# Routing a mixture of experts in two parts, and the next router's small loads behind the expert weights

## The chip, the cores and the metric

The kernel runs on one core of a Trainium2 chip. The metric is device time in microseconds of one launch. Three runs of the kernel before gave 2423.19, 2425.26 and 2428.99 us. Engines are named as the profile names them: PE (TensorE, with PEld for its weight loads), DVE (VectorE), ACT (ScalarE), POOL (GpSimd) and SP (SyncE, which here only starts DMAs). A small q behind a name (SPq, DVEq) is that engine's own instruction queue.

## What is computed

Four layers in a row, each a token mixer and then a mixture of experts, on 256 tokens of width 1024 in float32. The first two are an RWKV-7 mixer and a dilated attention, the last two are attention layers of a second block. What matters here is the mixture of experts, which is alike in all four:

```
def hierarchical_moe(x, w_rg, b_rg, w_re, b_re, w_g, w_u, w_d):
    g_prob = jax.nn.softmax((xt @ w_rg) + b_rg, axis=-1)
    g_val, g_idx = lax.top_k(g_prob, 1)                        # one group of 4
    e_logit = ((xt @ w_re) + b_re).reshape(n, 4, 8)
    e_logit = jnp.take_along_axis(e_logit, g_idx[:, :, None], axis=1)[:, 0]
    e_prob = jax.nn.softmax(e_logit, axis=-1)
    e_val, e_idx = lax.top_k(e_prob, 2)                        # two experts of its 8
    e_val = e_val / jnp.sum(e_val, axis=-1, keepdims=True)
    ...
    for g in range(4):                                         # 32 experts, 1024 -> 256 -> 1024
        hg = jax.nn.silu(jnp.einsum('nd,edf->nef', xt, w_g[g])) * jnp.einsum('nd,edf->nef', xt, w_u[g])
        y = y + jnp.einsum('nef,efd->nd', hg * comb[:, g, :, None], w_d[g])
```

The weights of the 32 experts are 96 MiB in each layer, and every layer reads all of them.

## The kernel before

The program is a row of blocks. At a block's end all five engines meet in a barrier, and the next block begins when the last of them has arrived. A mixture of experts is three or four such blocks: one that makes the features (k.xT), one that routes, one that computes the experts, and one that takes the sums.

**The stream of weights.** All big weights are units of mostly 1 MiB, listed in the order of their use. `ahead` (L365) lets SP start the loads of the units that a block needs, and of units of later blocks whose place in SBUF comes free in this one. A load into an occupied place waits for the semaphore `units_used` or `second_layers_used`, which PE raises when it has read what was there. The expert stage has 24 places of 1 MiB.

**Routing.** `route_parts` (L1921) builds the pieces, and two blocks use them. `route_phase` (L2131), for the first two layers, has PE compute the logits (L1971), turn the rows back into tokens (L1978), run 14 dummy products in `keep_awake` (L758), compute the ranks of each token within its expert (L1989), and start the sums by copying x into four PSUM banks (L1997, `start_sums`). `gate_route_phase` (L2162), for the last two, has PE run the long projection of a gate (L416) beside the routing. DVE's part is `choose` (L2033): a chain of small instructions, each waiting for the one before, from adding the bias to the logits (L2049) over the first selection (L2057 to L2061) and the gate weights (L2065 to L2084) to what needs the ranks: the key table that says which token goes to which place (L2086 to L2107), the spare places (L2096 to L2101) and the counts of tokens beyond an expert's 32 places (L2109 to L2115).

**Experts.** `experts_phase` (L2211) works through the 32 experts in 11 rounds of three experts and a spare place. In a round DVE builds a 0/1 table (`slots`, L2501) and the same times the gate weights (`gated`, L2503); PE gathers the tokens with it (`take_tokens`, L2324), turns tables (L2339, L2346), computes gate and up products (`first_layer`, L2366), the down product (`second_layer`, L2384) and scatters the results into the sums (L2396). ACT and DVE move PSUM to SBUF between them; L2513 is DVE's half of the gathered tokens. SP's block begins with the next layer's router, `load_router` (L1915 to L1918): ten small loads where the next layer is one of the first two, four where it is one of the last two. Then come one or two columns for the next norm (L2844), then `ahead`, and last the number of tokens beyond the places, which decides whether a fallback runs.

Of the kernel before, what the change touches and what calls it, by code (L numbers as in the profile page):

```python
# [23 lines left out]
P = 128  # L24
# [194 lines left out]
def make_core(nc, ctx, a):  # L219
# [27 lines left out]
    def sem(name):  # L247
# [34 lines left out]
    (k.route_logits, k.route_turned, k.route_ranks, k.route_steps, k.route_exp, k.route_rows, k.route_constants,  # L282
     k.embed_turned, k.embed_ready, k.gates_ready, k.sums_seeded) = (
        Signal(sem(name)) for name in (
            "route_logits", "route_turned", "route_ranks", "route_steps", "route_exponents", "route_rows", "route_constants",
            "embed_turned", "embed_ready", "gates_ready", "sums_seeded"))
# [1634 lines left out]
def route_parts(k, i, logits_at, ranks_at):  # L1921
# [15 lines left out]
    k.xm = c.take(TILES * D).rearrange("p (t s m) -> p t s m", t=TILES, s=K8)  # L1937
    k.moe_end = c.at
    before, ones = (c.take(P) for _ in range(2))
    chosen, rank, gates, over = (v3(c.take(TILES * EX), TILES, EX) for _ in range(4))  # L1940
    peak = c.take(1)
    totals, limit, above, pick, order_ = (c.take(EX) for _ in range(5))
    slots_of, theirs = (v3(c.take(2 * EX), 2, EX) for _ in range(2))
    largest, spare = c.take(ROUNDS), v3(c.take(2 * ROUNDS), 2, ROUNDS)
# [3 lines left out]
    ohg, eg, s4 = (v3(c.take(TILES * N_GROUPS), TILES, N_GROUPS) for _ in range(3))  # L1948
    sel, oh1, oh2, s8, e2 = (v3(c.take(TILES * PER_GROUP), TILES, PER_GROUP) for _ in range(5))
    cols = v3(c.take(8 * TILES), 8, TILES)  # L1950
    m0, mm, pg, m1, m2, ex, w1, w2 = (cols[:, j, :] for j in range(8))
    rw, rb = k.router[:, :, :], k.router_bias[:, :]
# [11 lines left out]

    assert TILES == 2, "each serves for the two slots of an expert too"
# [16 lines left out]
    def ranks(pe):  # L1982
        pe.wait_ge(k.route_steps.sem, k.route_steps.at(3))
# [3 lines left out]
        for n, terms in enumerate((((before, 0),), ((ones, 0), (before, 1)), ((ones, 0), (ones, 1)))):  # L1987
            for m, (w, tile) in enumerate(terms):
                mm_ = pe.matmul(k.ps[:, ranks_at, n * EX:(n + 1) * EX], w, chosen[:, tile], start=(m == 0),  # L1989
                                stop=(m == len(terms) - 1))  # L1990
        mm_.then_inc(k.route_ranks.sem, 1)

    def start_sums(pe):

        pe.wait_ge(k.route_steps.sem, k.route_steps.at(4))
# [13 lines left out]
    def exponents(act):  # L2009
        act.wait_ge(k.route_steps.sem, k.route_steps.at(1))  # L2010
        act.activation(eg, eg, ACT.Exp).then_inc(k.route_exp.sem, 1)
        act.wait_ge(k.route_steps.sem, k.route_steps.at(2))
# [19 lines left out]
    def choose(vec):  # L2032
# [33 lines left out]
        link(vec.reciprocal(pg, pg))  # L2066
        vec.wait_ge(k.route_exp.sem, k.route_exp.at(2))
        link(vec.tensor_scalar(w1, ex, 1.0, None, ADD))
        link(vec.reciprocal(w1, w1))
        link(vec.tensor_tensor(w1, w1, pg, MUL))  # L2070
        link(vec.tensor_tensor(w2, w1, ex, MUL))
        group = ohg.rearrange("p t (g a) -> p t g a", a=1)
# [4 lines left out]
        vec.sem_inc(k.route_steps.sem, 1)  # L2077
        link(vec.tensor_tensor(oh1, oh1, last(w1, PER_GROUP), MUL))
# [6 lines left out]
        vec.wait_ge(k.route_ranks.sem, k.route_ranks.at(1))  # L2085
        link(vec.tensor_copy(rank, v3(k.ps[:, ranks_at, 0:TILES * EX], TILES, EX)))  # L2086
        link(vec.tensor_copy(totals, k.ps[:, ranks_at, TILES * EX:(TILES + 1) * EX]))
        vec.sem_inc(k.route_steps.sem, 1)
        link(vec.tensor_scalar(chosen, chosen, -FAR, FAR, MUL, ADD))
# [41 lines left out]
def route_phase(k, i, end):  # L2131

    r = route_parts(k, i, 0, 4)
    with k.nc.Block() as block:
# [12 lines left out]
        @block.scalar  # L2147
        def _(act):
            r.exponents(act)
            r.move_rows(act)  # L2150
# [1468 lines left out]
```

## Time and profile before

| | us |
|---|---|
| three runs, median | 2425.26 |
| the profiled execution | 2422.5 |
| its span | 2420.8 |
| expert stages begin at (first `slots`, L2501) | 507.6, 1125.0, 1650.2, 2182.6 |
| PE busy over the span | 2212.5 (91%) |
| DVE busy over the span | 876.8 (36%) |
| moved by DMA | 602.05 MB, mean 249 GB/s |

In a timeline a row is a start, a duration, the engine, the line, the operation with what it writes and reads, and how often it stands there in a row; brackets give the idle time before it and what ended it. PE's float32 products stand as two instructions each. In a table by stretches a row gives each engine's busy time in the stretch, the granted clock of PE as a share of 2.4 GHz, the mean busy share of the 16 DMA engines and the GB/s moved.

### The profile page before, as it was taken

The numbers are of one execution on the slowest core, as the hardware profiler recorded it, in microseconds if no ns is written. First come the engines' busy times: TensorE is split into PE (matmuls) and PEld (weight loads), VectorE is DVE, ScalarE is ACT, GpSimd is POOL, SyncE is SP. The second block draws the span as 40 slices with busy tenths as digits, with TensorE's granted clock in tenths as the row PEclk, the third lists the DMA queues.
The fourth block names the chain that finished last, engine by engine and source line by source line (L and its number), as shares of the span: only waits on it lengthen the run. The fifth ranks groups of instructions, "written<-read, shape, count | busy, mean of one in ns | idle before, by whom it ended". The sixth has DMA issues, their size and how long they took to land. (4 is left out here: it accounts for less than half of the span.)

```text
span 2420.8 us, 38035 instructions
## 1 busy us (share of the span) xinstructions
PE 2212.5 (91%) x16241; PEld 1313.2 (54%) x16241; DVE 876.8 (36%) x1736; ACT 404.7 (17%) x729; POOL 22.1 (1%) x114
## 2 busy tenths in 40 slices
PE   5978998889988999998998899989998899899996
PEld 3748888564438668666443455445443455444442
DVE  5877886632114111324221262133111352132112
ACT  1023332010001000321000123121001224021001
POOL 0000000000000000000000000000000000000000
PEclk8989998799999999999999999999999899999998
DMA  9900000899996665126999633466999433567996
GB/s 377 357 1 3 3 3 23 334 365 420 420 418 238 220 225 192 70 80 277 421 421 419 209 122 122 184 256 266 422 421 412 140 124 120 195 275 301 421 421 250
DMA packets 139912, 602.05 MB, mean 249 GB/s; under 512 B 34840, under 2 KB 37976, under 8 KB 84960
## 3 DMA queue, kind: packets, MB, share of 16 engines
q1 hardware_dynamic: 126912, 591.66, 62.2%
q10 hardware_dynamic: 12576, 7.89, 1.2%
q8 instruction: 135, 2.21, 0.4%
q14 instruction: 33, 0.27, 0.0%
q0 software_dynamic: 256, 0.02, 0.0%
HBM read 598.46 MB, written 1.05 MB: 248 GB/s over the span
## 5 line engine op out<-in xcount | busy, mean ns | idle before, releaser
L2366 PE MATMUL ps<-store 128*32 128x512 f32 (+1 forms) x2816 | 322.9, 612 | 32.7 <-DMA store<-in_moe_w_up 17.4
L3125 PE MATMUL ps<-store,x_features 128*128 128x512 f32 x704 | 321.3, 600 | 4.8 <-PEq L2948 2.5
L416 PE MATMUL ps<-store 128*128 128x512 f32 x480 | 215.1, 609 | 10.9 <-PEq L767 7.9
L2366 PEld LDWEIGHTS ps<-store 128*32 128x32 f32 x2816 | 89.9, 112 | 235.1 <-issue 231.9
L3125 PEld LDWEIGHTS ps<-store,x_features 128*128 128x128 f32 x704 | 127.7, 191 | 136.6 <-issue 134.4
L2324 PEld LDWEIGHTS ps<-store 128*128 128x128 f32 x1408 | 162.9, 192 | 35.1 <-issue 24.7
L2324 PE MATMUL ps<-store 128*128 128x128 f32 x1408 | 165.7, 275 | 8.9 <-DVE store L2501 7.1
L448 PE MATMUL ps<-x_features,store 128*128 128x256 f32 x768 | 166.8, 379 | 0.9 <-PEq L767 0.9
L2384 PE MATMUL ps<-store 128*32 128x512 f32 (+1 forms) x1408 | 159.5, 593 | 4.2 <-issue 2.3
L416 PEld LDWEIGHTS ps<-store 128*128 128x128 f32 x480 | 93.1, 196 | 128.6 <-issue 128.5
L2396 PE MATMUL ps<-store 128*128 128x512 f32 x352 | 159.1, 594 | 0.0
L448 PEld LDWEIGHTS ps<-x_features,store 128*128 128x128 f32 x768 | 145.8, 190 | 22.9 <-issue 3.3
L2548 DVE TENSOR_TENSOR store<-ps,store 128x256 f32<-128x256 f32 x44 | 18.7, 425 | 348.4 <-ACT store L2466 348.4
L416 PE MATMUL ps<-store,x_features 128*128 128x512 f32 x320 | 144.7, 611 | 0.0
L2384 PEld LDWEIGHTS ps<-store 128*32 128x32 f32 x1408 | 44.0, 110 | 111.1 <-issue 110.8
L416 PEld LDWEIGHTS ps<-store,x_features 128*128 128x128 f32 x320 | 62.2, 196 | 77.5 <-issue 77.3
L2513 DVE COPY store<-ps 128x512 f32<-128x512 f32 x44 | 30.5, 692 | 198.3 <-PE ps L2324 198.0
L2396 PEld LDWEIGHTS ps<-store 128*128 128x128 f32 x352 | 63.3, 189 | 69.5 <-issue 67.9
L2466 ACT ACTIVATE store<-ps 128x256 f32<-128x256 f32 x44 | 16.9, 385 | 423.2 <-PE ps L2366 423.2
L2445 ACT ACTIVATE store<-ps 128x512 f32<-128x512 f32 x44 | 26.3, 597 | 318.5 <-PE ps L2324 318.5
L466 DVE SCALAR_TENSOR_TENSOR gate_rows<-store,condition,gate_rows 128x1024 f32<-128x1024 f32 x49 | 62.9, 1285 | 16.3 <-DMA store<-in_ada_w 11.9
L1339 PE MATMUL ps<-store 64*64 64x64 f32 x1536 | 56.3, 226 | 10.0 <-DVEq L1752 9.6
(431 smaller groups left out, 2319.7 us busy)
## 6 DMA issues: line engine op xcount, KB each, us to landing
store<-in_moe_w_gate SPq DMA_DIRECT2D x64, 1024.0 KB, 17.0
store<-in_moe_w_up SPq DMA_DIRECT2D x64, 1024.0 KB, 18.7
store<-in_moe_w_down SPq DMA_DIRECT2D x64, 1024.0 KB, 21.6
store<-in_w_exp_gate SPq DMA_DIRECT2D x64, 1024.0 KB, 14.9
store<-in_w_exp_up SPq DMA_DIRECT2D x64, 1024.0 KB, 16.9
store<-in_w_exp_down SPq DMA_DIRECT2D x64, 1024.0 KB, 18.2
store<-in_ada_w SPq DMA_DIRECT2D x48, 1024.0 KB, 13.9
store<-in_w_in SPq DMA_DIRECT2D x40, 1024.0 KB, 5.0
```

What stands on the lines that cost most here:

```text
L416: mm = pe.matmul(k.ps[:, set_ * 4 + tile * 2 + h, 0:n], xT[:, s, tile * P:(tile + 1) * P], w[:, kk, c0:c0 + n], start=(s == 0), stop=(s == ...
L448: mm = pe.matmul(k.ps[:, set_ * 4 + m // 2, (m % 2) * T:(m % 2 + 1) * T], w[:, kk, m * P:(m + 1) * P], xT[:, s, :], start=(s == 0 and m % ...
L466: link(vec.scalar_tensor_tensor(out=acc, in0=w[:, kk], scalar=k.cond[:, s:s + 1], in1=acc, op0=MUL, op1=ADD))
L1339: mm = pe.matmul(k.ps[half(cp), bank_, o * CH:(o + 1) * CH], lhsT(half(cp), o), rhs(half(cp), o), start=first and o == 0, stop=True, skip_ ...
L2324: mm = pe.matmul(k.ps[:, 4 + s // 4, (s % 4) * P:(s % 4 + 1) * P], k.xm[:, tile, s], slots[:, tile].rearrange("p w n -> p (w n)"), start=( ...
L2366: mm = pe.matmul(v3(k.ps[w * CAP:(w + 1) * CAP, 6, :], 2, F), xe[:, q % 2, s, w], both[:, :, s * F:(s + 1) * F], start=(s == 0), stop=(s = ...
L2384: mm = pe.matmul(k.ps[w * CAP:(w + 1) * CAP, 4 + h, :], hidT[:, q % 2, r, w * CAP:(w + 1) * CAP], both[:, r, h * HALF:(h + 1) * HALF], sta ...
L2396: pe.matmul(k.ps[:, 2 * tile + h, :], gatedT[:, q % 4, tile * P:(tile + 1) * P], out[:, h * HALF:(h + 1) * HALF], start=False, stop=True, ...
L2445: act.activation(xe[:, q % 2, 0:4].rearrange("p s w n -> p (s w n)"), k.ps[:, 4, :], ACT.Copy).then_inc(k.taken_act.sem, 1)
L2513: vec.tensor_copy(xe[:, q % 2, 4:8].rearrange("p s w n -> p (s w n)"), k.ps[:, 5, :]).then_inc(k.taken_vec.sem, 1)
L2548: vec.tensor_tensor(hid, k.ps[:, 6, F:2 * F], silu_out, MUL).then_inc(k.hidden_ready.sem, 1)
L3125: mm = pe.matmul(k.ps[:, 2 * (j % 2) + tile, :], x, row[:, 0:HALF], start=(s_ == 0), stop=(s_ == K8 - 1))
```

## The change

It has three parts.

1. **Routing is cut in two.** In `choose` the table of chosen experts is made right after the selection, PE's ranks follow, and the block ends with the key table. The gate weights (`weigh`), the spare places (`lend`) and the counts (`exceed`) move into the expert block: `weigh`, with `lend` at its head, between DVE's first `slots` and its first `gated`; `exceed` behind DVE's first two moves. Three copies of PSUM are gone, as the ranks stay in bank 7. In the first two layers PE's order becomes logits, rows, `start_sums`, ranks, 11 dummy products.
2. **Spare places read early.** PE reads the spare places of round 0 before it turns `gated`, behind a wait for the new semaphore `route_spare`.
3. **Small loads behind.** In the expert block `load_router` moves from SP's first place to behind `ahead`.

```
--- before.py
+++ after.py
@@ def route_phase
         def _(pe):
             r.logits(pe)
             r.turn_rows(pe)
-            keep_awake(k, pe, 3, 14)
+            r.start_sums(pe)
             r.ranks(pe)
-            r.start_sums(pe)
+            keep_awake(k, pe, 6, 11)
@@ def choose
         first_best(e2, m2, oh2, s8, PER_GROUP)
-        link(vec.tensor_tensor(ex, m2, m1, SUB))
-        vec.sem_inc(k.route_steps.sem, 1)
-
-        vec.wait_ge(k.route_exp.sem, k.route_exp.at(1))
-        link(vec.tensor_reduce(pg, eg, X, ADD))
...
         link(vec.tensor_tensor(s8, oh1, oh2, ADD))
         for tile in range(TILES):
             link(vec.tensor_tensor(v3(chosen[:, tile, 0:EXPERTS], N_GROUPS, PER_GROUP), group[:, tile].to_broadcast([P, N_GROUPS, PER_GROUP]),
                                    s8[:, tile:tile + 1].to_broadcast([P, N_GROUPS, PER_GROUP]), MUL))
         vec.sem_inc(k.route_steps.sem, 1)
+        link(vec.tensor_tensor(ex, m2, m1, SUB))
+        vec.sem_inc(k.route_steps.sem, 1)
+        link(vec.tensor_scalar(far, chosen, -FAR, FAR, MUL, ADD))
+
+        key, spare_key = k.key[:, :, :, 1:WIDE], k.key[:, :, :, 0]
+        vec.wait_ge(k.route_ranks.sem, k.route_ranks.at(1))
+        link(vec.tensor_tensor(key, by_round(rank), by_round(far), ADD))
+        link(vec.scalar_tensor_tensor(out=above, in0=totals, scalar=float(WIDE), in1=order_, op0=MUL, op1=ADD))
+        link(vec.tensor_reduce(largest, by_round(above), X, MAX))
+        link(vec.tensor_tensor(by_round(pick), by_round(above),
+                               largest.rearrange("p (q a) -> p q a", a=1).to_broadcast([P, ROUNDS, WIDE - 1]), ALU.is_equal))
+        link(vec.tensor_tensor(by_round(other), key, by_round(each(pick)), MUL))
+        link(vec.tensor_reduce(spare_key, by_round(other), X, ADD))
+        link(vec.tensor_scalar(spare_key, spare_key, float(CAP), None, SUB))
+
+    def weigh(vec):
+
+        link = lambda ins: k.vec_chain.link(vec, ins)
+        lend(vec)
+        vec.wait_ge(k.route_exp.sem, k.route_exp.at(2))
...
@@ def experts_phase
-            load_router(k, sp, i + 1)
             load_columns(k, sp, norm_columns(k, i))
             ahead(k, sp, n0 + 3 * EXPERTS)
+            load_router(k, sp, i + 1)
             overflow(sp, general)
...
             take_tokens(0)
+            pe.wait_ge(k.route_spare.sem, k.route_spare.at(1))
+            spare_homes(0)
             turn(-1, False, True)
             first_layer(0)
...
                 vec.tensor_tensor(slots, ids, column(k.key, q), ALU.is_equal).then_inc(k.slots_built.sem, 1)
+                if between is not None:
+                    between(vec)
                 wait_pair(vec, k.slots_built, q)
...
-            build(0)
+            build(0, r.weigh)
             take_tokens(0)
             move_gated(0)
+            r.exceed(vec)
             build(1)
```

SP's queue at the end of the first layer's expert block, before: the last two units of the next stage, then the read of the count (L2267).

```order
L361 DMA store<-in_ada_w 128x2x1024 [waits second_layers_used]
L361 DMA store<-in_at_w_qkv 128x2x1024 [waits second_layers_used] x2
L2267 TENSOR_LOAD store
L2267 ISA x2
L2268 COMPARE_AND_BRANCH
```

The same place in the changed kernel; the pair of `in_moe_router_e` and its bias stands four times in all.

```order
L362 DMA store<-in_ada_w 128x2x1024 [waits second_layers_used]
L362 DMA store<-in_at_w_qkv 128x2x1024 [waits second_layers_used] x2
L1919 DMA router<-in_moe_router_g 128x8x4
L1919 DMA router_bias<-in_moe_router_g_b 128x4
L1919 DMA router<-in_moe_router_e 128x8x8
L1919 DMA router_bias<-in_moe_router_e_b 128x8
...
L2287 TENSOR_LOAD store
L2287 ISA x2
```

Ten loads have come between the last unit and the read of the count, and none of them waits for a semaphore.

PE's queue in the routing block of the first two layers, before: 14 dummy products (L758), then the ranks, then the sums, then the block's end.

```order
L1978 MATMUL ps<-identity,x_features 128x128 x16
L758 MATMUL ps<-identity 128x128 x14
L1989 MATMUL ps<-store 128x33 [waits route_rows,route_constants,route_steps]
L1989 MATMUL ps<-store 128x33 x4
L1997 MATMUL ps<-x_tokens,identity 128x512 [waits route_steps]
L1997 MATMUL ps<-x_tokens,identity 128x512 x3
L2134 UNCONDITIONAL_BRANCH
```

The same place in the changed kernel.

```order
L1988 MATMUL ps<-identity,x_features 128x128 x16
L2007 MATMUL ps<-x_tokens,identity 128x512 [waits route_steps]
L2007 MATMUL ps<-x_tokens,identity 128x512 x3
L1999 MATMUL ps<-store 128x33 [waits route_rows,route_constants,route_steps]
L1999 MATMUL ps<-store 128x33 x4
L759 MATMUL ps<-identity 128x128 x11
L2155 UNCONDITIONAL_BRANCH
```

The sums stand before the ranks now, and the dummy products last.

## Rows read from the trace of the kernel before

**Rows 1.** PE's waits for DMA in the first expert stage: total, times, longest.

```profile
PE ps L2366 <- DMA store<-in_moe_w_up: 9.1, 3, 5.1
```

**Rows 2.** A stretch at the first expert stage's start (last number: GB/s of DMA).

```profile
512.00:514.00 2.00, 1.28 (x14) 0.43 (x16) 1.75 (x4) 0.08 (x1) 0.00 (x0) 1.00 1.03 238
```

**Rows 3.** Timeline of the same place: SP's loads and PE's first gate and up products.

```profile
512.87 7.07 PE L2366 MATMUL ps<-store 128*32 x64 [0.72 <-issue]
...
518.00 0.66 SPq L1918 DMA_DIRECT2D router_bias<-in_moe_router_e_b  x1
...
520.00 0.33 SPq L361 DMA_DIRECT2D store<-in_moe_w_gate  x1
```

**Rows 4.** Timeline of the first layer's routing, and its first `slots` and moves.

```profile
496.46 3.39 PE L758 MATMUL ps<-identity 128*128 128x128 f32 x28
...
500.17 1.27 PE L1989 MATMUL ps<-store 128*128 128x33 f32 x10 [0.32 <-ACT store L2007]
...
501.56 0.23 DVE L2086 COPY store<-ps 128x66 f32<-128x66 f32 x1
...
502.12 3.70 PE L1997 MATMUL ps<-x_tokens,identity 128*128 128x512 f32 x8 [0.68 <-DVEq L2088]
...
506.86 0.23 DVE L2115 TENSOR_TENSOR store<-store 128x64 f32<-128x64 f32 x1
...
507.61 0.43 DVE L2501 TENSOR_TENSOR store<-places,store 128x256 f32<-128x256 f32 x1 [0.52 <-PEq L2134]
...
511.97 0.69 DVE L2513 COPY store<-ps 128x512 f32<-128x512 f32 x1 [3.47 <-PE ps L2324]
```

**Rows 5.** Timeline of the third layer: its first `slots`.

```profile
1650.18 0.43 DVE L2501 TENSOR_TENSOR store<-places,store 128x256 f32<-128x256 f32 x1 [5.53 <-PEq L2167]
```

**Rows 6.** Timeline of the first expert block's end, and three stretches behind it.

```profile
723.80 4.71 SPq L361 DMA_DIRECT2D store<-in_at_w_qkv  x2
724.19 0.27 PE L2433 MATMUL ps<-identity 128*128 128x128 f32 x1
...
730.18 1.22 DVE L2588 COPY x_tokens<-ps 128x1024 f32<-128x1024 f32 x1 [8.71 <-PEq L2272]
...
728.00:740.00 12.00, 8.07 (x57) 8.11 (x58) 5.48 (x10) 2.56 (x4) 0.00 (x0) 0.72 1.03 409
...
728.50:744.00 15.50, 11.19 (x76) 10.88 (x77) 8.44 (x16) 4.45 (x7) 0.45 (x1) 0.78 0.93 369
...
760.00:800.00 40.00, 40.00 (x182) 34.28 (x181) 4.61 (x4) 3.75 (x2) 0.00 (x0) 1.00 0.63 222
```

**Rows 7.** Timeline of the first router's ten loads, and a stretch in it.

```profile
102.83 10.59 SPq L1918 DMA_DIRECT2D router_bias<-in_moe_router_g_b  x1
...
114.14 2.95 SPq L1918 DMA_DIRECT2D router_bias<-in_moe_router_e_b  x1
...
120.31 0.66 SPq L1918 DMA_DIRECT2D router_bias<-in_moe_router_e_b  x1
...
114.00:116.00 2.00, 2.00 (x6) 0.81 (x6) 1.79 (x9) 0.00 (x0) 0.00 (x0) 1.00 1.07 263
```

**Rows 8.** Timeline of the second and third expert blocks' ends, and stretches behind them.

```profile
1333.57 0.91 SPq L361 DMA_DIRECT2D store<-in_w_in  x1
...
1343.03 1.23 DVE L2588 COPY x_tokens<-ps 128x1024 f32<-128x1024 f32 x1 [3.51 <-PEq L2272]
...
1864.27 2.53 SPq L361 DMA_DIRECT2D store<-in_w_in  x1
...
1872.41 1.22 DVE L3002 TENSOR_REDUCE statistics<-ps 128x1 f32<-128x1024 f32 x1 [3.63 <-PEq L2272]
...
1336.00:1338.00 2.00, 2.00 (x24) 0.65 (x20) 0.69 (x1) 0.00 (x0) 0.00 (x0) 1.00 1.05 390
...
1334.50:1348.00 13.50, 8.00 (x43) 2.51 (x41) 5.40 (x9) 2.51 (x3) 0.00 (x0) 0.95 0.96 357
...
1866.80:1880.00 13.20, 5.06 (x22) 1.80 (x15) 5.67 (x9) 6.26 (x10) 0.00 (x0) 0.84 0.91 341
```

More of the change, by code:

```diff
@@ L1937, in route_parts @@
     k.xm = c.take(TILES * D).rearrange("p (t s m) -> p t s m", t=TILES, s=K8)
+    k.out = c.take(D)
+    o = Carver(k.out, D)
+    gates, over = (v3(o.take(TILES * EX), TILES, EX) for _ in range(2))
+    peak = o.take(1)
+    limit, pick = (o.take(EX) for _ in range(2))
+    slots_of, theirs = (v3(o.take(2 * EX), 2, EX) for _ in range(2))
+    spare = v3(o.take(2 * ROUNDS), 2, ROUNDS)
+    ohg, eg = (v3(o.take(TILES * N_GROUPS), TILES, N_GROUPS) for _ in range(2))
+    oh1, oh2 = (v3(o.take(TILES * PER_GROUP), TILES, PER_GROUP) for _ in range(2))
+    cols = v3(o.take(8 * TILES), 8, TILES)
     k.moe_end = c.at
     before, ones = (c.take(P) for _ in range(2))
[L1940 to L1944, printed above, removed]
+    chosen, far = (v3(c.take(TILES * EX), TILES, EX) for _ in range(2))
+    above, order_ = (c.take(EX) for _ in range(2))
+    largest = c.take(ROUNDS)
     other = v3(c.take(TILES * EX), TILES, EX)
@@ L2084, in choose, with lend @@
         link(vec.tensor_copy(k.gate[:, :, :, 1:WIDE], by_round(gates)))
[L2085 to L2089, printed above, removed]
-        link(vec.scalar_tensor_tensor(out=above, in0=totals, scalar=float(WIDE), in1=order_, op0=MUL, op1=ADD))
-        link(vec.tensor_reduce(largest, by_round(above), X, MAX))
-        link(vec.tensor_tensor(by_round(pick), by_round(above),
-                               largest.rearrange("p (q a) -> p q a", a=1).to_broadcast([P, ROUNDS, WIDE - 1]), ALU.is_equal))
+        link(vec.tensor_tensor(over, gates, each(pick), MUL))
+        link(vec.tensor_reduce(k.gate[:, :, :, 0], by_round(over), X, ADD))
+    def lend(vec):
+        link = lambda ins: k.vec_chain.link(vec, ins)
         vec.wait_ge(k.route_constants.sem, k.route_constants.at(2))
@@ L2125, in route_parts @@
     r = Core()
-    r.logits, r.turn_rows, r.ranks, r.start_sums, r.copy_rows, r.move_rows = logits, turn_rows, ranks, start_sums, copy_rows, move_rows
+    r.logits, r.turn_rows, r.ranks, r.start_sums, r.copy_rows = logits, turn_rows, ranks, start_sums, copy_rows
     r.exponents, r.constants, r.choose, r.close = exponents, constants, choose, close
+    r.weigh, r.lend, r.exceed = weigh, lend, exceed
     return r
 def route_phase(k, i, end):
-    r = route_parts(k, i, 0, 4)
+    r = route_parts(k, i, 0)
     with k.nc.Block() as block:
@@ L2225, in experts_phase @@
     hidT = c.take(2 * 2 * P).rearrange("p (b r n) -> p b r n", b=2, r=2)
-    out = c.take(D)
+    out = k.out
     xe = c.take(2 * K8 * P).rearrange("p (b s w n) -> p b s w n", b=2, s=K8, w=WIDE)
@@ L2352, in _, with spare_homes @@
             spare = {}
+            def spare_homes(q):
+                spare[q] = [pe.value_load(k.spare[0:1, z, q:q + 1], min_val=0, max_val=BESIDE.stop - 2 + z) for z in range(2)]
             def first_layer(q):
-                spare[q] = [pe.value_load(k.spare[0:1, z, q:q + 1], min_val=0, max_val=BESIDE.stop - 2 + z) for z in range(2)]
+                if q:
+                    spare_homes(q)
                 taken_out(q)
@@ L2579, in experts_phase @@
     k.turned.close(ROUNDS + 1)
+    r.close()
 def moe_sums_phase(k):
```

73 lines of the change are left out of this document (37 added, 36 removed).

## The prediction

> **What bounds the kernel now.** The page first: PE is busy 91% of the span, and the chain that ended last says nothing of the places in question, so the change has to be read stage by stage. In an expert stage two things run against each other. PE waits for weights in the first one three times, 9.1 us in all [rows 1], so there the stage's end follows DMA: what moves the start of the stream moves the end. I therefore looked in the stretches for the place where DMA is not full. A full queue moves some 409 GB/s [rows 6], and 512 to 514 has only 238 [rows 2], so it ran dry near 512 + 2 x 238 / 409 = 513.2. The timeline says what ended the gap. SP had finished the router's ten loads at 518.66 and started the next weights only at 520.00, when PE's first gate and up products ended (512.87 + 7.07 = 519.94) and gave three places back [rows 3]. So the small loads at the head of SP's queue cost nothing there: the gap is closed by PE. The third view is the end of an expert block, where the loads go. PE ends at 724.46, SP's last unit has been started at 728.51, and DVE begins the next block at 730.18 [rows 6], 1.67 us behind SP: SP is already the last to reach that barrier, held by a queue of transfers that takes a unit every 2.36 us. At the ends of the second and third block SP is done 8.55 and 5.61 us before DVE begins [rows 8], or 6.9 and 3.9 us early with that 1.67 taken off. The fourth layer loads no router.
>
> **Part 1, routing, first two layers.** Before, DVE's chain ends the block: from the copy of the ranks at 501.56 to 507.09 stand 22 instructions, 0.25 us each, and `slots` begins at 507.61 [rows 4]. After, seven stand behind the ranks. PE: it is free for the sums at 496.5, where the dummy products began; a little of the rows' work is still in it then, so the sums (3.70) end at 500.4, the ranks (1.27) at 501.6, 11 dummy products as 22 instructions at 3.39 / 28 = 0.121 end at 504.3 [rows 4]. What the ranks wait for is there: ACT's copy of the rows released them at 500.17 and now stands ahead of the second exponent, so it is earlier. DVE: 501.7 + 7 x 0.25 = 503.5. PE is last, and from the last arrival to `slots` there are 0.5 us (507.61 - 507.09), so `slots` begins at 504.8 instead of 507.6: 2.8 us earlier. The sums may run partly at PE's lower clock there, which takes up to 0.3 of it.
>
> Against that stands what `weigh` and `lend` add between `slots` and DVE's half of the gathered tokens. They are 15 instructions at 0.20 to 0.28, 3.6 us; with `slots` (0.46) and `gated` (0.45) DVE is free for the copy 4.5 us after `slots` began. Before, the copy began 511.97 - 507.61 = 4.36 behind it, waiting for PE [rows 4]. So the cover, PE's gather, nearly holds: 0.13 us are lost, and if the chain were a fifth slower, 0.9. PE's early read of the spare places lies beside the same gather; the idle 0.72 before its first product [rows 3] is the most it can give, and since DVE's copy ends 0.2 before that product, I take nothing. `exceed` lies beside 7 us of products. Net 2.35 to 2.65 a layer, say 2.5. As the gap of DMA is closed by that first product, the whole stream shifts with it: **-5.0** for two layers.
>
> **Part 1, last two layers.** DVE sat idle 5.53 us before `slots` [rows 5], since PE's gate projection ends that block. Shorter `choose` gives nothing there, the 0.13 stays: **+0.3** for two, up to +1.0.
>
> **Part 3, the loads.** Three queues are touched: SP's, the barrier at its end, and the ring of transfers. At the front they gave no time back (above). At the end of the first expert block ten loads come behind the last unit, with the queue full. No row shows that, but one shows the same ten loads behind a full queue: the first router's. There the second load was held for 10.59 us and the fourth for 2.95, and the tenth was started at 120.97. DMA ran dry at 114 + 2 x 263 / 409 = 115.3 [rows 7]. So the ten end **5.7 us after the queue runs dry**; in rows 2 and 3 it is 518.66 - 513.2 = 5.5. The small loads let SP go on only when nearly all in front of them has moved. At the first block's end the queue holds, from 728.5 on, 15.5 x 369 = 5720 KB, which at 409 GB/s lasts 14.0 us [rows 6]: dry at 742.5, the tenth load started 5.6 later at 748.1, DVE's next block at 749.8 instead of 730.18: **+19.5**. The next stage can't give it back: PE is busy 40.00 of 40.00 us in it, with DMA at 222 GB/s [rows 6].
>
> At the second block's end there are four loads. The queue moves 13.5 x 357 = 4820 KB, 524 of it a row that ACT loads, so it is dry 4296 / 390 = 11.0 us after 1334.5, at 1345.5. The fourth load of rows 7 ended at 117.09, 1.8 behind dry, and these four end between 0 and 1.8 behind it. With 1.5, near the row: 1347.0, and the next block at 1348.7 instead of 1343.03: **+5.7** (0 if the loads aren't held). Third block: 13.2 x 341 = 4501 KB less 1049 of ACT's is 8.9 us, dry at 1875.7, the next block at 1878.9 instead of 1872.41 [rows 8]: **+6.4** (0 to 6.7).
>
> The Trainium skill speaks against this. Its page "DMA: Bandwidth & Descriptors" (section "Anatomy of one DMA — SWDGE (gpsimd) path") calls descriptor generation a small, variable cost and says that a lot of descriptors can be emitted before the incremental cost shows up. By that rule the loads would be as cheap as when nothing is ahead of them; it is the second rival below, and rows 7 disagree with it: 10.59 us for one start.
>
> **The sum.** -5.0 + 0.3 + 19.5 + 5.7 + 6.4 = +26.9 on the profiled 2422.5, so 2449.4. The median of the runs is 2.8 above that execution, so I forecast **2452**.
>
> **The rivals.**
> 1. *The loads hold SP at the first block's end only.* There PE had long been done; in the other two SP is 6.9 and 3.9 us early, and if `in_w_in`'s transfers leave the ring more room, four loads go in beside PE's last products. For it: 4.3 MB were in flight there against 5.7 MB, in other pieces. Against: SP's last unit at the third block's end took 2.53 us, so that queue was full too. It gives 2425.3 + 14.8 = 2440.
> 2. *Starting a small load is cheap.* In rows 7 the six behind the fourth took 120.97 - 117.09 = 3.9, 0.65 each. Then ten cost 6.5 us at the first block's end, four cost 2.6 and hide in SP's slack: +6.5 - 4.7 = +1.8, 2427. Against it: rows 7.
> 3. *Faster: the barrier isn't held by SP.* If the 5.7 us between PE's end and 730.18 are not SP's, loads behind the last unit delay nothing, and the routing's gain stays: -4.7 with PE's dummy products last, -6.6 if these don't hold the block and DVE's 503.5 does (3.4 less 0.13 for each of two layers, less the 0.3 that the last two lose), 2418.7. It decides from the point where SP's last start lies more than 1.7 us before the next block. Against it: in rows 6 the 1.67 behind SP fits the read of the count and the barrier, against 0.52 behind DVE's own end in rows 4, where no count is read.
> 4. *The change doesn't cut the routing:* the ranks would come later than 501.6, since the sums now stand ahead of them. Each us there costs a us of the 2.5; gone altogether, the time is 2457.
>
> **How the numbers follow.** Forecast 0.72 (with rival 4 in it as its upper end, 2457 to 2459), rival 1 0.14, rival 2 0.09, rival 3 0.05. The range takes in rival 1 and the upper end: 2440 to 2459, which leaves out 0.14 for the two last rivals and a little above. A measurement of this kernel tells about 0.2% (4.9 us) from no change. Slower by more: 0.86. Within: rival 2 and half of rival 3, 0.11. Faster: 0.03.
>
> **What would show it.** In the changed kernel's timeline: ten small loads behind the last `in_at_w_qkv`, one of them held some 10 us, the next block's first DVE instruction near 747 (749.8 less 2.5) and PE idle some 22 us there, against 7.5 before; idle gaps of PE 6 us longer at the second and third block's ends; `slots` of the first layer near 504.8; DMA's gap at the expert stage 2.5 us shorter. I would be wrong if the small loads' starts took 0.7 us each at the block's end, or if the next block began before SP's last start.

## The result, and the profile after

| | before | after |
|---|---|---|
| median of runs taken side by side | 2426.85 (4 runs) | 2452.43 (4 runs) |
| the profiled execution | 2422.5 | 2451.45 |
| its span | 2420.8 | 2449.7 |
| first `slots` of the four layers | 507.6, 1125.0, 1650.2, 2182.6 | 505.9, 1139.8, 1672.5, 2211.6 |

The ratio is 1.0113, 95% interval 1.0094 to 1.0132: slower. The ratio stands for 27 us, the two medians lie 25.6 apart, and the forecast was 2452.

SP's queue at the end of the first expert block of the changed kernel comes first (timeline: start, duration, engine, line, operation, count; brackets give the idle time before and its releaser), with the engines that wait for it. It answers to [rows 6].

```profile
721.87 4.89 SPq L362 DMA_DIRECT2D store<-in_at_w_qkv  x2
726.81 2.37 SPq L1919 DMA_DIRECT2D router<-in_moe_router_g  x1
729.22 9.54 SPq L1919 DMA_DIRECT2D router_bias<-in_moe_router_g_b  x1
738.80 0.55 SPq L1919 DMA_DIRECT2D router<-in_moe_router_e  x1
739.40 3.30 SPq L1919 DMA_DIRECT2D router_bias<-in_moe_router_e_b  x1
742.75 0.55 SPq L1919 DMA_DIRECT2D router<-in_moe_router_e  x1
...
745.93 0.65 SPq L1919 DMA_DIRECT2D router_bias<-in_moe_router_e_b  x1
...
722.05 0.27 PE L2462 MATMUL ps<-identity 128*128 128x128 f32 x1
...
748.25 1.23 DVE L2621 COPY x_tokens<-ps 128x1024 f32<-128x1024 f32 x1 [28.91 <-PEq L2292]
...
750.00 1.41 PE L759 MATMUL ps<-identity 128*128 128x128 f32 x5 [27.67 <-PEq L2618]
```

PE has ended at 722.32 and SP starts its last small load at 745.93; the next block's first DVE instruction stands 1.67 us behind the end of that start (746.58), the same 1.67 as before. One start is held 9.54 us: it is the one behind the first load of 1024 pieces (`in_moe_router_g`, 8 pieces of 16 bytes for each of 128 partitions). DVE's idle time is put down to PE's queue, but PE had been done for 26 us: it had only arrived at the barrier. The stretches of the same place show the queue running dry (last number GB/s).

```profile
738.00:740.00 2.00, 0.00 (x0) 0.00 (x0) 0.00 (x0) 0.00 (x0) 0.00 (x0) 0.50 0.91 309
740.00:742.00 2.00, 0.00 (x0) 0.00 (x0) 0.00 (x0) 0.00 (x0) 0.00 (x0) 0.50 0.68 177
742.00:744.00 2.00, 0.00 (x0) 0.00 (x0) 0.00 (x0) 0.00 (x0) 0.00 (x0) 0.50 0.24 21
```

By the prediction's own reckoning the queue is dry at 740 + 2 x 177 / 409 = 740.9, and the tenth load has been started 5.7 us later. Next, the second and the third end in the changed kernel, which answer to [rows 8], and the stretch in which the queue runs dry at the second.

```profile
1353.97 5.14 SPq L1919 DMA_DIRECT2D router_bias<-in_b_route_group  x1
...
1359.76 2.81 SPq L1919 DMA_DIRECT2D router_bias<-in_b_route_expert  x1
...
1363.67 1.22 DVE L2621 COPY x_tokens<-ps 128x1024 f32<-128x1024 f32 x1 [10.49 <-PEq L2292]
...
1891.91 5.17 SPq L1919 DMA_DIRECT2D router_bias<-in_b_route_group  x1
...
1897.72 2.78 SPq L1919 DMA_DIRECT2D router_bias<-in_b_route_expert  x1
...
1901.69 1.23 DVE L3035 TENSOR_REDUCE statistics<-ps 128x1 f32<-128x1024 f32 x1 [10.78 <-PEq L2292]
...
1360.00:1362.00 2.00, 0.00 (x0) 0.00 (x0) 0.00 (x0) 0.00 (x0) 0.00 (x0) 0.50 0.84 206
```

DVE idles 10.5 and 10.8 us there, against 3.51 and 3.63 before [rows 8]. Last, the first layer's routing and start, which answers to [rows 3, 4].

```profile
498.45 3.60 PE L2007 MATMUL ps<-x_tokens,identity 128*128 128x512 f32 x8
501.89 1.20 PE L1999 MATMUL ps<-store 128*128 128x33 f32 x10
502.92 2.70 PE L759 MATMUL ps<-identity 128*128 128x128 f32 x22
...
504.83 0.19 DVE L2091 TENSOR_SCALAR store<-store 128x22 f32<-128x22 f32 x1
505.92 0.42 DVE L2530 TENSOR_TENSOR store<-places,store 128x256 f32<-128x256 f32 x1 [0.90 <-PEq L2155]
...
509.87 0.43 DVE L2534 TENSOR_TENSOR store<-store 128x256 f32<-128x256 f32 x1
510.28 0.69 DVE L2544 COPY store<-ps 128x512 f32<-128x512 f32 x1
...
511.18 1.06 PE L2393 MATMUL ps<-store 128*32 x8 [0.38 <-DVE store L2544]
...
518.31 0.33 SPq L362 DMA_DIRECT2D store<-in_moe_w_gate  x1
```

The sums, the ranks and the dummy products stand as drawn up; DVE's chain ends 0.60 before PE's, which ends at 505.62, and `slots` follows 0.30 behind that.

**Where the 28.9 us between the two spans went**, from marks in the two timelines. *Route* is from the bias add at the head of DVE's chain to `slots`, *stage* from there to the start of PE's last product of the expert block (0.27 us long), *end* from there to the next block's first DVE instruction. Where a text below says that a block begins so many us behind PE, it is this *end*.

| change, us | layer 1 | layer 2 | layer 3 | layer 4 |
|---|---|---|---|---|
| route | -3.62 | -2.64 | 0 | 0 |
| stage | -0.45 | -1.12 | -0.22 | -0.07 |
| end | +20.21 | +6.97 | +7.16 | 0 |
| ahead of the bias add, from the block end before it | +1.93 | -0.65 | +1.70 | -0.26 |

No instruction in the stretches of the last row was changed. They differ from kernel to kernel all the same: the first layer's bias add stands between 492.2 and 497.9 us in the twelve kernels of this document. Two runs below show one source of such differences.

### The profile page after: what moved, and what is told of

The parts are those of the page before. It is cut to its first block and busy times, and to the rows that moved or that the text cites. A ratio compares the mean times of both kernels' runs of the same rounds, so it can differ in the third digit from the quotient of the medians.

```text
span 2449.7 us, 38003 instructions
## 1 busy us (share of the span) xinstructions
PE 2214.3 (90%) x16229; PEld 1314.6 (54%) x16229; DVE 873.7 (36%) x1720; ACT 404.8 (17%) x729; POOL 22.0 (1%) x114
## 3 DMA queue, kind: packets, MB, share of 16 engines
q8 instruction: 135, 2.21, 0.4%
```

## Experiments

All medians stand beside runs of the kernel before on the same chip. Two kernels, `e5_late_spare` and `e6_sums_last`, were run once each, so only their rows are read, and not their times.

### Which part costs, and which pays: a square of loads and routing

**Loads at the head again, routing new** (`e1_front`). In `experts_phase` of the changed kernel:

```
+            load_router(k, sp, i + 1)
             load_columns(k, sp, norm_columns(k, i))
             ahead(k, sp, n0 + 3 * EXPERTS)
-            load_router(k, sp, i + 1)
```

> The changed kernel with the small loads back at the head of SP's queue (part 3 undone, parts 1 and 2 kept). Theory (the loads at the blocks' ends are the whole loss): the next block after the first, second and third expert stage begins again about 6.0, 0.8 and 0.9 us after PE's end instead of 26.2, 7.8 and 8.1, some 32 us in all. But the first stage now begins early enough for the ten loads in front to count: they end 5.5 us after the queue has run dry, near 518.7 on the old clock, while PE's first products end near 516.3, so the first weights start 2.4 us later than in the changed kernel. Together near 2420, 6 us under the kernel before. Rival (part 3 was needed for part 1 to give anything): the stream of the first stage is held by the loads altogether and the time is 2424 or more.

Measured: 2420.98 against 2422.61, ratio 0.9991 (0.9976 to 1.0006). The time is the one expected, but 6 us under the kernel before was expected too, and this can't be told from no change. The three ends are as before (the first 6.0 us behind PE, the others 0.8 and 0.9). The routing gain stays in the second layer, but is lost in the first one. SP's last small load and first weights there:

```profile
520.03 0.66 SPq L1919 DMA_DIRECT2D router_bias<-in_moe_router_e_b  x1
520.73 0.43 SPq L362 DMA_DIRECT2D store<-in_moe_w_gate  x1
```

The first gate and up products of that kernel end at 511.15 + 7.07 = 518.2, and the weights start at 520.73, 2.5 us later, as expected. The stage loses more than that, 4.1 us: PE's waits for `in_moe_w_up` in it are 12.1 us against 8.5. From bias add to PE's last product the first layer takes 231.24 us, 230.80 before, 226.73 with the loads behind.

**Loads behind, routing old** (`e2_behind_only`): the kernel before, with the third part alone.

> The kernel before with part 3 alone. Theory: nothing is won at the front, where PE's first products close the gap at 520.0, and the three ends cost what they did in the changed kernel: next block near 749.8 instead of 730.2, about 6 and 6.5 us more at the second and third end, 2458 to 2460 in all. Rival (the front was worth something too): PE's first wait for weights near 662 shrinks and the time is under 2455.

Measured: 2460.27, ratio 1.0146 (1.0113 to 1.0179). The ends are 26.2, 7.8 and 8.1 us behind PE, as in the changed kernel (26.2, 7.8, 8.1). All of the loss is the third part's.

**Loads in quiet blocks, routing new** (`e9_quiet_full`). No expert block loads a router. The second layer's ten loads go to the block of the dilated attention, in which SP had nothing to do, the four of the last two layers to the head of the joint projection.

```
@@ def experts_phase
-            load_router(k, sp, i + 1)
@@ def dilated_phase
+        @block.sync
+        def _(sp):
+            load_router(k, sp, 1)
@@ def second_front_phase
+            load_router(k, sp, DEPTH + i)
             ahead(k, sp, end)
```

> As e8_quiet, but with SP running ahead in the first expert block as in both kernels. What the long queue alone costs there: theory, the next block again begins 6.0 us behind PE's last product instead of 0.8, since SP's last start of a big unit is held, and the next stage gives nothing back: e8_quiet + 5.2, that is 2414. Rival (the units fetched ahead are worth their wait): the next stage is 3 to 5 us shorter with them than in e8_quiet, and the two kernels are equal within 2 us.

Measured: 2415.20 against 2423.29, ratio 0.9974 (0.9958 to 0.9989), faster, with the whole interval under 1. The third end is back to 0.9 us, the second to 0.8, the first to 6.4.

**Loads in quiet blocks, routing old** (`e12_quiet_old_route`), the fourth corner.

> The kernel before with its router loads moved away from the expert blocks as in e9_quiet_full (before the dilated attention, and at the head of the joint projections), and nothing of parts 1 and 2. It completes a square of four: routing old or new, loads at the head of SP's queue or in a quiet block. Theory (with the old routing the gap of DMA is closed by PE's first products, so the loads at the head cost nothing; with the new routing they do): from bias add to PE's last product of the first layer's experts 230.8 us as in the kernel before, with the first weights started some 7.1 us behind its first product, the same median as before within 2 us, while e9_quiet_full was 6 to 8 us below it. Rival (the loads at the head cost by themselves and the routing gives nothing): 227 us from bias add to PE's last product as with e9_quiet_full, and a time of 2416 to 2418.

Measured: 2422.10 against 2424.72, ratio 0.9990 (0.9978 to 1.0002), which can't be told from no change; its first layer takes 230.54 us from bias add to PE's last product. The two rows that show why are PE's first products and SP's first weights of this kernel.

```profile
512.96 7.07 PE L2365 MATMUL ps<-store 128*32 x64 [0.72 <-issue]
...
520.09 0.33 SPq L361 DMA_DIRECT2D store<-in_moe_w_gate  x1
```

The products begin at 512.96, so the weights start 7.13 us behind them. Before it was 520.00 - 512.87 = 7.13 too, with ten loads at the head [rows 3]. With the old routing the loads at the head are free and PE closes the gap, as the prediction said. By its time only the corner with the new routing and quiet loads differs from the kernel before; these rows tell all four apart. With the new routing that is no longer so: the gap is closed by whichever comes last, and in `e1_front` it was the small loads. Neither "behind" nor "at the head" was the place for them.

### What holds SP: the place, the queue in front, or the pieces

**A short queue in front** (`e4_short_queue`). In the first expert block SP starts only this block's units (`issue` up to `n0 + 3 * EXPERTS` in place of `ahead`), then the ten loads.

> The changed kernel, loads behind, but in the first expert block SP starts no units of the next stage, so that the ten small loads stand behind a queue that drains about 10 us earlier. Theory (the loads are held until the queue in front of them is dry, plus 5.6 us): the hold ends near 715, the tenth load starts near 720, before PE's end, so the next block begins under 1 us behind PE; the other two ends stay as they are; 2426 to 2428 in all. Rival (ten small loads take some 20 us of SP wherever they stand, or the units left for the next block come too late for PE): the next block begins 5 us or more behind PE, or PE waits for weights in the next stage, 2435 or more.

Measured: 2423.25, ratio 1.0001 (0.9989 to 1.0014). SP's queue and the stretches of that place:

```profile
691.99 1.36 SPq L1919 DMA_DIRECT2D router<-in_moe_router_g  x1
693.39 12.39 SPq L1919 DMA_DIRECT2D router_bias<-in_moe_router_g_b  x1
...
712.60 0.66 SPq L1919 DMA_DIRECT2D router_bias<-in_moe_router_e_b  x1
...
705.00:710.00 5.00, 5.00 (x37) 1.73 (x30) 2.09 (x4) 0.00 (x0) 0.00 (x0) 1.00 0.63 168
```

The hold is longer still, 12.39 us, but it lies beside PE's products: dry at 705 + 5 x 168 / 419 = 707.0 (419 is the rate of the stretch before), tenth load started by 713.26, 6.2 us later, and PE's last product begins at 719.39. The next block begins 0.80 us behind it. The tenth start was expected near 720 and the time at 2426 to 2428; the queue ran dry earlier than reckoned, and the time is 3 us lower. So the hold costs only what stands behind PE's end. The second and third end still cost 7 us each, which takes back what this gave.

**Another queue** (`e3_act_queue`). ACT starts the loads in the changed kernel, one in each of its rounds 1 to 10:

```
+                if q and i + 1 < 2 * DEPTH:
+                    for dst, src in router_loads(k, i + 1)[q - 1:q]:
+                        act.dma_start(dst, src).then_inc(k.router_landed.sem, 16)
```

> The changed kernel with the small loads started by ACT, one in each round of the expert stage, none by SP. Theory (what holds a start is the ring of its own queue, full of 1 MiB units on SP's side, empty on ACT's): each of ACT's starts takes 0.5 to 0.7 us, no block's end waits for SP beyond the 6 us at the first, and the time is 2418 to 2419, 1 to 2 us under the variant with the loads in front. Rival (the 16 DMA engines are shared, so small loads are held behind the big ones whoever starts them): ACT's starts take up to 10 us, its moves come late, and the time is over 2425.

Measured: 2426.70, ratio 1.0010 (0.9994 to 1.0025), a miss by 8 us. The time is the rival's, but not for the rival's reason. Two of ACT's starts, the second with SP's starts around it:

```profile
539.86 0.57 ACTq L2505 DMA_DIRECT2D router<-in_moe_router_g  x1
...
596.25 2.21 SPq L362 DMA_DIRECT2D store<-in_moe_w_gate  x1
597.94 0.35 ACTq L2505 DMA_DIRECT2D router_bias<-in_moe_router_e_b  x1
598.50 2.21 SPq L362 DMA_DIRECT2D store<-in_moe_w_up  x1
```

No start of ACT is held: they take 0.33 to 0.59 us, the second here while SP's take 2.21 behind their full queue. But ACT's stand 14 to 25 us apart; ten in a row on its queue were not tried. The first end takes 6.8 us, the others 0.8 and 0.9. But the loads now run inside the stages that DMA bounds: from `slots` to PE's last product the first three stages take 219.6, 219.3 and 223.1 us, against 216.1, 216.1 and 221.1 with the loads behind. These 3.5, 3.2 and 2.0 us are what the forecast left out. PE's waits for `in_moe_w_up` in the first one are 10.9 us against 8.5. The page "DMA: Bandwidth & Descriptors" of the Trainium skill (section "Issuing engines are not separate DMA queues") says that starting DMAs from several engines saves only the sequencer's time, since the transfers interleave on the same engines. The 3.5 us agree. It calls that time usually small beside the DMA itself; here one start of SP was held 9.54 us, and taking the small loads off SP made this end 26.2 - 6.8 = 19.4 us shorter.

**Fewer pieces** (`e10_whole_rows`). Each router weight is laid down as it lies in DRAM, so that a load is 128 pieces, one for each partition, and the logits take two products for one:

```
-        small.append((rw[:, :, 0:N_GROUPS], a["moe_router_g"][i].rearrange("(p k) g -> p k g", k=K8)))
+        small.append((flat[:, 0:32], a["moe_router_g"][i].rearrange("(p k) g -> p (k g)", k=K8)))
...
-            small.append((rw[:, :, at:at + PER_GROUP], a["moe_router_e"][i, g].rearrange("(p k) e -> p k e", k=K8)))
+            small.append((flat[:, 32 + 64 * g:96 + 64 * g], a["moe_router_e"][i, g].rearrange("(p k) e -> p (k e)", k=K8)))
```

The logits of this kernel are not the reference's, so tokens go to other experts; apart from the logits as many products and loads run.

> The changed kernel, loads behind the weights as there, but each router weight is laid down in SBUF as it lies in DRAM, so that a load is 128 pieces of 128 to 1024 bytes instead of 1024 pieces of 16 or 32 (1024 of 128 in the last two layers). The logits then take two products for one: 3.8 us become up to 7.5 in each of four layers. Theory A (the number of pieces is what holds SP): no start behind the full queue takes over 2.5 us, the ten are started some 12 us after PE's last product and not 24, and the next block begins 8 to 14 us behind it instead of 26; at the second and third end 1 to 4 instead of 7.8 and 8.1. Time 2452 - 15 - 5 - 5 + 15 = 2442, and 2427 if the added products hide. Theory B (any load behind a full queue is held until it is nearly dry): one start of 9 to 10 us again, the ends stay 26, 7.8 and 8.1, time 2452 to 2467.

Measured: SP at the first end.

```profile
728.89 2.36 SPq L1919 DMA_DIRECT2D router<-in_moe_router_g  x1
731.29 1.08 SPq L1919 DMA_DIRECT2D router_bias<-in_moe_router_g_b  x1
732.41 0.43 SPq L1919 DMA_DIRECT2D router<-in_moe_router_e  x1
732.88 3.15 SPq L1919 DMA_DIRECT2D router_bias<-in_moe_router_e_b  x1
...
741.86 0.43 SPq L1919 DMA_DIRECT2D router_bias<-in_moe_router_e_b  x1
```

The start that took 9.54 us takes 1.08, and none is over 3.15 (theory A said 2.5). The next block begins 19.7 us behind PE instead of 26.2, and at the second and third end 0.9 and 1.5 us instead of 7.8 and 8.1. So the pieces are what made a small load hold SP for so long, and four loads without them hide in SP's slack, as the prediction's second rival had it. At the first end theory A holds only in part: ten in a row still take 13.4 us and the next block was expected 8 to 14 us behind PE. By its stretch from 742 to 744 (189 GB/s) this queue runs dry at 742 + 2 x 189 / 409 = 742.9, and the tenth start ends at 742.28: with few pieces the ten are started while the queue drains, and with many they end 5.7 us behind its end. The time, 2460.63, is no verdict on either theory: the doubled logits made each of the three stretches from a block's end to the next bias add 6 to 9 us longer, more than the 3.7 expected.

The three ends allow an estimate of what is counted. At the first end a unit is 256 pieces (128x2 of 4 KB) and its start takes 2.36 us. If a start waits until as many pieces have gone as the load before it has, 1024 pieces are four such units, 9.4 us (9.54 measured), and 128 pieces are half a unit, 1.2 us (1.08 to 1.23 measured in five starts of this kernel, though one took 3.15 behind one of 0.43). At the second and third end the units of `in_w_in` are 512 pieces of 2 KB and take some 2.6 us, so 1024 pieces are 5.2 us; measured were 5.14 and 5.17. With the short queue the units ahead are 128 pieces each, 1024 would be eight of them, and the queue was nearly dry before that. The same rows also fit "until the queue is nearly dry", and no run was made to part the two.

### The two other parts

**Spare places read late** (`e5_late_spare`). `spare_homes(0)` and its wait stand behind `turn(-1, ...)` again, the rest as in the changed kernel.

> The changed kernel with its second part undone: PE reads the spare places of round 0 after it has turned the gated table. Theory (the read lies beside PE's wait for DVE's copy): from the first slots to the first gate and up product 5.26 us in each layer as in the changed kernel, within 0.1. Rival (the read stands on the path): 0.3 to 0.7 us more in each layer, 2 us in the time.

Measured, PE's turn of the gated table and its first gate and up product in the first layer:

```profile
513.19 0.44 PE L2368 MATMUL ps<-identity,store 128*128 128x128 f32 x2
515.26 1.06 PE L2393 MATMUL ps<-store 128*32 x8 [1.63 <-issue]
```

`slots` began at 508.76, so the product comes 6.50 us behind it, and 6.3 in the other three layers, against 5.26: the rival was right, and by more than it said. Where the read follows the turn, 1.63 us of issue stand between PE's last work and the product (1.39 to 1.42 in the other layers). In the kernel before it followed the turn too, for 0.72 [rows 3]; there the gated table was built by 508.49 and the turn began at 511.77, so PE's queue could pass the turn's wait early. The first part makes that table late (509.87 in the rows of after, 3.95 behind `slots`), and then a read behind the turn can't begin until it is there. That this is the reason for 1.63 against 0.72 is a reading of these rows; no run shows when the read itself began. The second part buys nothing; it keeps the first from costing 1.0 us or more a layer.

**PE's order of before in the routing block** (`e6_sums_last`: 14 dummy products, ranks, sums):

> The changed kernel with PE's order of before in the routing block of the first two layers: 14 dummy products, ranks, sums, instead of sums, ranks, 11 dummy products. Theory (DVE's seven instructions behind the ranks and PE's end set slots; with the sums last PE ends 0.6 to 1.1 us later): from bias add to slots 11.2 to 11.7 us in the first layer against 10.6 in the changed kernel, 14.2 before, and as much more in the second. Rival (the order is of no account, DVE's chain sets it): 10.6 in both.

Measured: 11.29 us from bias add to `slots` in the first layer, against 10.60 changed and 14.22 before. In the second it took 11.48, against 11.58 changed and 10.6 to 11.0 in seven other kernels with the changed order, so of the second layer this says little. In the first layer eight kernels with the changed order took 10.6 to 11.0, so the order is worth 0.3 to 0.7 us of the first layer's 3.6, by one profile, and the cut of DVE's chain the most of it.

### A version that beats both

In `e8_quiet` the loads stand in quiet blocks as above, and the first expert block has the short queue:

```
-            ahead(k, sp, n0 + 3 * EXPERTS)
-            load_router(k, sp, i + 1)
+            if i == 0:
+                issue(k, sp, n0 + 3 * EXPERTS)
+            else:
+                ahead(k, sp, n0 + 3 * EXPERTS)
```

> The changed kernel with no router load in any expert block: the second layer's ten loads open the block of the dilated attention, where SP has nothing to do and DMA is idle, and the four loads of the third and fourth layer open the block of the joint projection. In the first expert block SP starts only the units of this block (the short queue of e4_short_queue). Theory (the time was lost only because small loads with many pieces stand behind a full queue at a barrier): each next block begins 0.8 to 1.1 us behind PE's last product at all four ends, the routing keeps its 3.6 and 2.6 us, and the time is that of e4_short_queue less 7.0 for each of the second and third end: 2423.3 - 14.0 = 2409, with 4 us either way for the stretches between, which changed by that much from kernel to kernel. Rival (the loads cost wherever they stand: the small loads delay the units of the projection behind them, or the ten loads the dilated attention): the gain of 7 at each end comes back as 3 to 7 us in those blocks, and the time is 2416 to 2423, no better than before.

Measured: 2410.48 against 2423.29, ratio 0.9947 (0.9931 to 0.9963). The units fetched ahead at that place saved nothing that shows: from the next block's start to the second layer's bias add it takes 376.4 us without them, 380.6 in `e9_quiet_full` with them, and 377.4 in `e3_act_queue` and `e12_quiet_old_route`, which fetch them too. Against `e9_quiet_full` the medians differ by 4.7, near the 5.2 expected, but that is partly luck: in the profiles the end is 5.6 us shorter and that stretch 4.2, while the stretch ahead of the third bias add is 4.3 longer. The first end in this kernel, and then in the one with the long queue (PE's last product, and the next block's first one):

```profile
721.66 0.27 PE L2464 MATMUL ps<-identity 128*128 128x128 f32 x1
724.21 2.02 PE L759 MATMUL ps<-identity 128*128 128x128 f32 x16 [2.28 <-PEq L2620]
```

```profile
721.59 0.27 PE L2461 MATMUL ps<-identity 128*128 128x128 f32 x1
729.72 1.62 PE L759 MATMUL ps<-identity 128*128 128x128 f32 x6 [7.86 <-PEq L2617]
```

The 8 us from PE's last product and the 8 behind them, first with the short and then with the long queue (the third number from the end is the granted clock):

```profile
721.66:729.66 8.00, 5.40 (x45) 4.97 (x44) 5.44 (x9) 2.51 (x3) 0.00 (x0) 1.00 0.56 196
729.66:737.66 8.00, 7.11 (x46) 6.48 (x45) 5.33 (x12) 1.94 (x4) 0.45 (x1) 1.00 1.02 412
```

```profile
721.59:729.59 8.00, 0.27 (x2) 0.00 (x0) 1.23 (x1) 1.02 (x1) 0.00 (x0) 0.81 1.03 408
729.59:737.59 8.00, 7.87 (x55) 7.90 (x56) 4.22 (x8) 1.49 (x2) 0.00 (x0) 0.76 1.03 409
```

After 2.28 us without work PE keeps its full 2.4 GHz. After 7.86 us it comes back at the lower level, 1.2 GHz: a mean of 0.76 over 8 us is 3.84 us at half the clock, so the full clock is back at 733.4, 3.7 us into the block's work.

## Why the prediction was right

**The mechanism held, step by step.** SP was the last to reach the barrier, and at the first end the next block stands 1.67 us behind its last start in both kernels. The ten loads end 5.7 us after the queue runs dry, as forecast from [rows 7] and [rows 3]. The end cost +20.21 against +19.5 forecast. The loads alone (`e2_behind_only`) give the three ends to 0.1 us. PE's idle time there is 27.67 us; the "some 22" of the prediction does not follow from its own terms, 7.5 + 19.5 = 27. The first rival (only the first end held) falls with the 10.5 and 10.8 us of DVE's idle time; the third (the barrier isn't held by SP) with the 1.67. (Its 6.6 us need 3.6 for each layer, 507.6 - 504.0, where 3.4 is written; nothing rests on it.)

**That the median met 2452 within 0.5 us is partly luck.** In the profiles the time grew by 28.9 us, and 26.9 were forecast. The layers' routing and stages gave 8.1 us where 4.7 were forecast, the three ends cost 34.3 where 31.6 were, and the stretches between added 2.7 that had no term.

**The second rival** was a rule of the Trainium skill, page "DMA: Bandwidth & Descriptors", section "Anatomy of one DMA — SWDGE (gpsimd) path", that many descriptors can be emitted before their cost shows up. That section is on starts by GpSimd, and these are SP's, so it never was a rule for them. Taken as one, the trace disagrees behind a full queue: 9.54 us for one start, 1.08 with the router weights in 128 pieces. On an empty queue the same ten starts of `e12_quiet_old_route` take 0.55 to 0.70 each, and there the trace agrees.

**Second and third end**: +6.97 and +7.16 against +5.7 and +6.4. The term mis-sized most is the time at which the queue runs dry. At the second end it was forecast 3.3 us behind PE's last product, and is 1360 + 2 x 206 / 390 = 1361.1, 5.2 behind it; at the third it was forecast 4.2 behind and is 5.2 behind too. Why it runs dry later stays open. The 1.5 us from dry to the end of the fourth start were right (1362.57; 1.7 at the third end). The 1.67 us from SP's last start to the next block, taken over from the first end, are only 1.10 and 1.19 here (1363.67 - 1362.57, 1901.69 - 1900.50), which takes back about a third of it.

**Routing**: -3.62 and -2.64 for `slots`, against 2.8 less up to 0.3. With the 1.93 us taken off by which this profile runs late, the sums end at 500.12 (forecast 500.4), the ranks at 501.16 (501.6), the dummy products at 503.69 (504.3), and `slots` begins at 503.99 (504.8). So the terms mis-sized are four small ones: 0.3 for the sums, which began 0.2 earlier and took 3.60 and not 3.70, 0.2 each for the ranks and the dummy products, which overlap what stands before them, and 0.2 for the way from PE's end to `slots` (0.30, not 0.5). The 0.3 us set aside for PE's lower clock weren't needed: the granted clock was 0.50 in the stretch 495 to 498 and 0.89 in 498 to 500, so it was back at 498.4, as the sums began at 498.45. The gap in the stream of weights is 3.6 us shorter, not 2.5: the first weights start at 518.31 - 1.93 = 516.4 instead of 520.0. That the stage behind is shorter by a further 0.45 and 1.12 was not forecast; the first layer's waits for `in_moe_w_up` fell from 9.1 to 8.5 us [rows 1]. The second layer's did not fall (8.2 and 8.5), so its 1.12 stay open. The second layer's -2.64 is low for this change: in seven other kernels with the changed order its route took 10.6 to 11.0 us and not 11.58.

**The 0.13 us for `weigh` ahead of the copy** did not come: from `slots` to DVE's copy 510.28 - 505.92 = 4.36, the same as before [rows 4], in spite of 15 instructions between. They took 3.6 us as forecast, and DVE now has no idle time ahead of the copy: PE's gather and DVE's chain end together, so a longer chain would show. The last two layers lost nothing. But the step "PE's early read ... I take nothing" was right for the wrong reason. I held it against the idle 0.72 as a possible gain. `e5_late_spare` shows it to be the cover of a loss of 1.0 to 1.25 us a layer, which the first part would otherwise have made.

**The stretches between** (+2.72 in all) had no term. They change from kernel to kernel where no instruction changed. In two profiles PE does the same work behind the second end, and its clock returns at different times. First the long queue (`e9_quiet_full`), PE's work resuming at 1343.49 after 6.51 us of idle time, then the short one (`e8_quiet`), 1332.55, after 6.51 us too. The second row of each is a stretch of 2 us in which the clock returns:

```profile
1348.71:1354.71 6.00, 5.25 (x18) 2.90 (x19) 1.82 (x4) 0.12 (x1) 1.33 (x3) 1.00 0.42 60
1347.49:1349.49 2.00, 0.03 (x1) 0.06 (x1) 1.45 (x4) 1.34 (x4) 0.07 (x1) 0.93 0.00 0
```

```profile
1337.76:1343.76 6.00, 5.24 (x9) 2.69 (x10) 1.77 (x4) 0.14 (x1) 1.33 (x3) 0.50 0.42 60
1342.55:1344.55 2.00, 2.00 (x5) 1.04 (x4) 1.85 (x3) 0.00 (x0) 0.00 (x0) 0.52 0.36 55
```

The 6 us stretches lie 5.2 us behind the resumption. In the first PE runs at 1.00, in the second still at 0.50. By the stretches of 2 us the clock is back 4.3 us behind the resumption in the one and 11.9 behind it in the other, and 7.6 us at half the clock cost up to 3.8, by estimate. From the second end to the third bias add the two took 282.6 and 286.8. That difference of 4.3 is larger than any in the table's last row; that the clock made those is likely but not shown. What sets the moment was not tried.

## What to carry to other kernels

Behind a small load of a thousand pieces, the engine's next start is held until much of what stands in front has moved (5 to 12 us here). Put such loads where that queue is empty and nobody waits for the engine, or lay the data down so that a load has one piece a partition; never between a full queue and a barrier. A prefetch queue that crosses a barrier has the same price in small (5 to 6 us here): end it where the block's own loads end, unless the next block lacks the data. When one chain is shortened, look at once at what now comes last: here the loads in front had been free only because the routing was slow, and the spare places only because the gate table was early.

## What the runs showed of the hardware

- How long SP is held depends on the pieces of the load before, not on its bytes: behind a load of 16 KB in 1024 pieces the next start took 9.54 us with units of 256 pieces ahead, 5.14 and 5.17 with units of 512 pieces, 12.39 in the short queue (units of 128), and 1.08 where the same 16 KB were 128 pieces.
- ACT's starts, 14 to 25 us apart, were never held (0.33 to 0.59 us), also while SP's queue was full, but a stage bound by DMA was 3.5 us longer with the transfers in it.
- PE kept its full clock over 2.28 us without work and had lost it after 7.86. After equal pauses of 6.51 us the clock came back 7.6 us later in one profile than in another with the same work, worth up to 3.8 us by estimate.
- With two register reads by PE between its turn of the gated table and its first product, 1.39 to 1.63 us of issue stood there when the table came late, and 0.72 when it had long been built.
